# Layer 1 on each core: queries, choice of pairs and expert gather joined into one stage of two half-sets of heads

## The diff under test

`route_own`, `queries_own`, `top_pairs` and `gathered` become one function, `own_experts`, without meetings of the engines in between. The eight heads are handled as two parts of four. VectorE copies queries and scores of the first eight groups, ScalarE those of the last eight. VectorE chooses for the first four heads, then for the other four. GpSimd makes the complete expert number. After the first part the 64 experts of that part are turned and fetched, for tokens 0 to 13, into partitions 0 to 63 of the 14 ring buffers, with one indirect DMA per token; after the second part the other 64 rows of each go into partitions 64 to 127. A buffer's semaphore counts 32 for its first filling. Tokens from 14 on are fetched with one indirect DMA of 128 rows, as before. The `pick` functions take the number of heads and of the part's slots as arguments; layer 0 calls them with eight heads and computes what it did.

```diff
                 picks = eb("picks", [P, 3, P])
                 if last:
+                    ffn = eb("ffn", [P, D_MODEL])
                     with nc.sbuf_tensor("h3T", [P, KC, P], F32) as h3T:
                         normalise(nc, rows, h3T, modT, 16, PS, ident, 1, hrow=hrow)
-                        route_own(nc, D, layer, h3T, PS, ident, picks)
-                    ffn = eb("ffn", [P, D_MODEL])
-                    gathered(nc, D, hrow, picks, ffn[:], row_loaded[BUFS_DENSE:], PS, ident)
+                        own_experts(nc, D, layer, h3T, hrow, picks, ffn[:], row_loaded[BUFS_DENSE:], PS, ident)
                     finish(nc, D, layer, ffn, rows, gcol, PS, ident, 1)
                 else:
                     hh, hl = eb("hh", [P, KC, TOK], F32R), eb("hl", [P, KC, TOK], F32R)
@@ -2052,109 +2051,46 @@
 PICK_SEMS = "e_ready exp_ready compared seconds_step seconds_ready slots_ready slots_kept turned dve_step "
 
...
-def second_keys(pool, S, K, picks, nt):
+def second_keys(pool, S, K, slot_of, heads, joined):
 
     step = Chain(pool, S("seconds_step"))
 
     def seconds(t):
         one, first = K["one"][:], K["if"][t % 2]
         i2 = first[:].rearrange("p (h x) k -> p h x k", x=2)
-        sl = picks if t == nt - 1 else K["sl"]
+        sl = slot_of(t)
         pool.wait_ge(S("compared"), t + 1)
-        one4 = one.rearrange("p (h k) r -> p h k r", h=8)
+        one4 = one.rearrange("p (h k) r -> p h k r", h=heads)
         step(pool.tensor_tensor(one4, one4, bc(i2[:, :, 1, :], 2, TOPK), ALU.mult))
         for n in (8, 4):
             step(pool.tensor_tensor(one[:, :, 0:n], one[:, :, 0:n], one[:, :, n:2 * n], ALU.add))
         step(pool.tensor_tensor(one[:, :, 0:2], one[:, :, 0:2], one[:, :, 2:4], ALU.add))
-        if t and t < nt - 1:
+        if joined:
+            step(pool.tensor_tensor(sl[:, 1, :], one[:, :, 0], one[:, :, 1], ALU.add))
+            pool.wait_ge(S("slots_ready"), t + 1)
+            pool.tensor_tensor(sl[:, 1, :], sl[:, 1, :], sl[:, 0, :], ALU.add).then_inc(S("seconds_ready"), 1)
+            return
+        if t and t < NT - 1:
             pool.wait_ge(S("turned"), t)
         pool.tensor_tensor(sl[:, 1, :], one[:, :, 0], one[:, :, 1], ALU.add).then_inc(S("seconds_ready"), 1)
 
     return seconds
 
...
+        dve.tensor_tensor(K["one"][:], bc(hl[:, 1].rearrange("p h k -> p (h k)"), 2, TOPK), bc(numbers, 1, heads * TOPK), ALU.is_equal).then_inc(S("compared"), 1)
+        ch(dve.tensor_tensor(one, bc(hl[:, 0].rearrange("p h k -> p (h k)"), 2, TOPK), bc(numbers, 1, heads * TOPK), ALU.is_equal))
         ch(dve.tensor_tensor(one4, one4, bc(i2[:, :, 0, :], 2, TOPK), ALU.mult))
         ch(dve.tensor_reduce(sl[:, 0, :], one, AX, ALU.add))
+        if joined:
+            ch(dve.tensor_scalar(sl[:, 0, :], sl[:, 0, :], float(P), None, ALU.mult))
         dve.wait_ge(S("exp_ready"), t + 1)
         ch(dve.tensor_reduce(K["sum"][:], tv[:], AX, ALU.add))
         ch(dve.reciprocal(K["sum"][:], K["sum"][:]))
-        dve.tensor_tensor(sl[:, 2, :].rearrange("p (h k) -> p h k", h=8), tv[:], bc(K["sum"][:], 2, TOPK), ALU.mult).then_inc(S("slots_ready"), 1)
-
-    one = PS[:, 4:8, :].rearrange("p b (a r) -> p (b a) r", r=TOPK)
+        dve.tensor_tensor(sl[:, 2, :].rearrange("p (h k) -> p h k", h=heads), tv[:], bc(K["sum"][:], 2, TOPK), ALU.mult).then_inc(S("slots_ready"), 1)
+
+    one = PS[:, 4:4 + heads // 2, :].rearrange("p b (a r) -> p (b a) r", r=TOPK)
     numbers = PS[:, 3, 0:TOPK]
     ch(dve.tensor_copy(numbers, iota[:, 0:TOPK]))
...
+def own_experts(nc, D, layer, hT, hrow, picks, out, row_loaded, PS, ident):
+
+    BUFS, WB, PARTS, HEADS_IN = len(row_loaded), 4, 2, 4
+    GROUPS = 2 * HEADS_IN
+    HP = P // PARTS
+    with Phase(nc, PICK_SEMS + "k_loaded w0_loaded w1_loaded w2_loaded w3_loaded acc_ready q_dve q_act s_ready s_dve s_act kept index_ready rest_ready zeroed h_hi h_lo one_ready told dots "
+                   "gelu_ready weight_ready added") as ph:
+        S = ph.sem
+        K = pick_tiles(ph, HEADS_IN)
+        iota, scores, keys = ph.sb("iota", [P, P]), ph.sb("scores", [P, PARTS, GROUPS, P]), ph.sb("keys", [P, 16, P])
+        wt, qT = ph.sb("wqt", [P, WB, KC, P]), ph.sb("pqT", [P, 2, P])
+        number, index, gate = ph.sb("x_number", [P, P]), ph.sb("x_index", [P, P], U32), ph.sb("x_gate", [P, P])
+        raised, upper = ph.sb("x_raised", [HP, P]), ph.sb("x_upper", [HP, P], U32)
+        ring = ph.sb("x_ring", [P, BUFS, 2 * D_MODEL])
+        hi, lo = ph.sb("x_hi", [P, D_MODEL], F32R), ph.sb("x_lo", [P, D_MODEL], F32R)
+        one = ph.sb("x_one", [P, P], F32R)
+        dot, act_of = ph.sb("x_dot", [P, OWN]), ph.sb("x_act", [P, OWN])
+        spot = ph.sb("x_spot", [P, 2, 2 * OWN])
+        told = lambda n: PS[:, 2 * (n % 2):2 * (n % 2) + 2, :].rearrange("p b n -> p (b n)")
+        sums = PS[0:OWN, 4:6, :]
+        u_row = lambda n: ring[:, n % BUFS, 0:D_MODEL]
+        v_row = lambda n, c: ring[:, n % BUFS, D_MODEL + c * 512:D_MODEL + (c + 1) * 512]
+        score_bank = lambda g: 2 + 4 * (g % 2)
+
+        def slot_of(part):
+            return picks[:, :, part * HP:(part + 1) * HP]
+
+        def wait_kept(eng, name, g):
+            if g < GROUPS:
+                eng.wait_ge(S(name + "_dve"), g + 1)
+            else:
+                eng.wait_ge(S(name + "_act"), g - GROUPS + 1)
+
+        def wait_row(eng, n):
+            eng.wait_ge(row_loaded[n % BUFS], 16 * (n // BUFS + PARTS))
+
+        with nc.Block() as block:
+            @block.sync
+            def _(sp):
+                for g in range(16):
+                    if g >= WB:
+                        sp.wait_ge(S("acc_ready"), g - WB + 1)
+                    sp.dma_start(wt[:, g % WB], D["wq"][layer, g]).then_inc(S(f"w{g % WB}_loaded"), 16)
+                    if g == 0:
+                        sp.dma_start(keys[:], D["keys"][layer]).then_inc(S("k_loaded"), 16)
+                        sp.dma_start(iota[:], D["c_iota"]).then_inc(S("k_loaded"), 16)
+
+            @block.gpsimd
+            def _(pool):
+                seconds = second_keys(pool, S, K, slot_of, HEADS_IN, True)
+                pool.memset(spot[:], 0.0).then_inc(S("zeroed"), 1)
+                pool.memset(out, 0.0).then_inc(S("zeroed"), 1)
+                for part in range(PARTS):
+                    q = slice(part * HP, (part + 1) * HP)
+                    seconds(part)
+                    pool.wait_ge(S("kept"), 3 * part + 1)
+                    if part:
+                        pool.tensor_copy(upper[:], raised[:]).then_inc(S("index_ready"), 1)
+                        pool.wait_ge(S("index_ready"), part + 1)
+                    else:
+                        pool.tensor_copy(index[q], number[q]).then_inc(S("index_ready"), 1)
+                        pool.wait_ge(S("index_ready"), 1)
+                    for n in range(BUFS):
+                        where = (upper if part else index)[0:HP, n:n + 1]
+                        pool.indirect_dma_start(ring[q, n, :], None, D["puv"], bass.IndirectOffsetOnAxis(where, 0)).then_inc(row_loaded[n], 16)
+                pool.wait_ge(S("rest_ready"), 1)
+                for n in range(BUFS, OWN):
+                    pool.wait_ge(S("added"), n - BUFS + 1)
+                    pool.indirect_dma_start(ring[:, n % BUFS, :], None, D["puv"], bass.IndirectOffsetOnAxis(index[:, n:n + 1], 0)).then_inc(row_loaded[n % BUFS], 16)
+
+            @block.tensor
+            def _(pe):
+                def queries_of(g):
+                    pe.wait_ge(S(f"w{g % WB}_loaded"), 16 * (g // WB + 1))
+                    if g >= 2:
+                        wait_kept(pe, "q", g - 2)
+                    for k in range(KC):
+                        mm = pe.matmul(PS[:, g % 2, 0:P], wt[:, g % WB, k, :], hT[:, k, :], start=(k == 0), stop=(k == KC - 1))
+                    mm.then_inc(S("acc_ready"), 1)
+
+                def scores_of(g):
+                    wait_kept(pe, "q", g)
+                    if g >= 2:
+                        wait_kept(pe, "s", g - 2)
+                    pe.matmul(PS[:, score_bank(g), 0:P], qT[:, g % 2, :], keys[:, g, :], start=True, stop=True).then_inc(S("s_ready"), 1)
+
+                def turn(part):
+                    pe.wait_ge(S("slots_ready"), part + 1)
+                    pe.wait_ge(S("seconds_ready"), part + 1)
+                    rows = (part + 1) * HP
+                    for i in range(2):
+                        mm = pe.transpose(PS[0:rows, 6 + part, i * P:(i + 1) * P], picks[:, 1 + i, 0:rows], ident[:])
+                    if part:
+                        mm = pe.transpose(PS[0:HP, 6 + part, 2 * P:3 * P], picks[:, 1, HP:P], ident[:])
+                    mm.then_inc(S("turned"), 1)
+
+                def tell(n):
+                    if n >= 2:
+                        pe.wait_ge(S("dots"), n - 1)
+                    for c in range(2):
+                        for i, half in enumerate((hi, lo)):
```

(132 more changed lines are left out.)

83 lines of the change are left out of this document (removed).

## The program it belongs to

```python
def peer_ffn(h, wq, keys, u, v):
    q = (x @ wq).reshape(ntok, PEER_HEADS, 2, PEER_HALF)            # 8 heads, 2 halves of 128
    scores = jnp.einsum('nhpd,hpkd->nhpk', q, keys)                 # 128 keys per half
    sub_val, sub_idx = lax.top_k(scores, PEER_TOPK)                 # 16 of 128
    cand = sub_val[:, :, 0, :, None] + sub_val[:, :, 1, None, :]    # 16 x 16 pairs
    top_val, top_pos = lax.top_k(cand, PEER_TOPK)                   # 16 pairs per head
    e1 = take(sub_idx[:, :, 0], top_pos // PEER_TOPK)
    e2 = take(sub_idx[:, :, 1], top_pos % PEER_TOPK)
    expert = e1 * PEER_NKEYS + e2
    g = jax.nn.softmax(top_val, axis=-1)
    act = gelu(einsum('nd,nhkd->nhk', x, u[expert]))
    return einsum('nhk,nhkd->nd', g * act, v[expert])
```

## Where the time went without the edit

| | |
|---|---|
| time, median of 3 runs | 3243.31 us (3241.49 to 3251.97) |
| profiled execution | 3245.96 us |
| span of its slowest core, core 3 | 3244.2 us |
| spans of the 8 cores | 3204.4 to 3244.2 us |
| busy: PE, VectorE, ScalarE, GpSimd | 86%, 59%, 32%, 32% |
| core 3: queries of layer 1 | 2855.4 to 2897.5 us |
| core 3: choice of pairs | 2897.5 to 2943.4 us |
| core 3: gather, first to last dot product | 2953.0 to 3218.3 us |

### One profiled run, no edit

One profiled execution on the slowest core, in us unless ns is written; L12 is line 12 of the kernel. 1 busy time (PEld: TensorE's weight loads), 2 busy tenths in 40 slices (PEclk: granted clock), 3 DMA queues, 4 the chain that ended last, 5 costly groups with the idle time before them and its releaser, 6 DMA issues. The chain is left out here.

```text
span 3244.2 us, 55974 instructions; the slowest of 8 cores (3204.4 to 3244.2 us)
## 1 busy us (share of the span) xinstructions
PE 2800.3 (86%) x22564; PEld 2371.3 (73%) x22564; DVE 1917.2 (59%) x3915; ACT 1034.7 (32%) x1891; POOL 1039.1 (32%) x780
## 2 busy tenths in 40 slices
PE   5997999766998786999999999986997997546997
PEld 3896888653898776989888888973896886342443
DVE  4633554546398994777777777776523545345333
ACT  2333443221343352333333333332424432101111
POOL 2331001123666782333333333326331012004331
PEclk8998999768899898999999999996777997667998
DMA  6620000120454368999999999956610001236997
GB/s 206 241 92 20 3 3 3 35 98 13 151 157 143 143 234 283 305 302 303 298 312 298 305 304 300 301 191 241 234 53 20 3 3 35 97 118 215 338 337 269
DMA packets 178712, 568.30 MB, mean 175 GB/s; under 512 B 16406, under 2 KB 88214, under 8 KB 154136
## 3 DMA queue, kind: packets, MB, share of 16 engines
q1 hardware_dynamic: 128344, 336.12, 32.5%
q0 software_dynamic: 49536, 226.51, 19.9%
q10 hardware_dynamic: 576, 2.10, 0.2%
HBM read 527.94 MB, written 36.73 MB: 174 GB/s over the span
## 5 line engine op out<-in xcount | busy, mean ns | idle before, releaser
L2584 PE MATMUL PS<-hh,uh 128*128 128x384 f32 x768 | 260.1, 339 | 8.2 <-DVE ul L2669 8.1
L2738 POOL DMA_INDIRECT x_ring<-pu,x_index x128 | 164.6, 1286 | 308.8 <-DVE x_dot L2765 289.6
L2595 PE MATMUL PS<-vh,wh 128*128 128x512 f32 x768 | 239.1, 392 | 27.8 <-DVE wl L2696 27.8
L2584 PE MATMUL PS<-hh,ul 128*128 128x384 f32 x768 | 259.5, 338 | 0.0
L2584 PE MATMUL PS<-hl,uh 128*128 128x384 f32 x768 | 259.2, 337 | 0.0
L2738 POOL DMA_INDIRECT x_ring<-pv,x_index x128 | 151.9, 1187 | 318.2 <-DVE ffn L2771 281.2
L2676 DVE TENSOR_TENSOR vl<-v,vh 128x1024 fp32r<-128x1024 f32 x128 | 156.9, 1226 | 149.2 <-ACT vh L2621 135.2
L2595 PE MATMUL PS<-vh,wl 128*128 128x512 f32 x768 | 238.1, 391 | 0.0
L2595 PE MATMUL PS<-vl,wh 128*128 128x512 f32 x768 | 238.0, 391 | 0.0
L2846 DVE CUSTOM_DVE_ANT_0 x_ring<-x_ring,PS 128x1024 f32<-128x1024 f32 x88 | 107.5, 1222 | 164.8 <-DMA x_ring<-puv,x_index 162.2
L597 POOL TENSOR_TENSOR w_lo<-w_raw,w_hi 128x1024 fp32r<-128x1024 f32 (+2 forms) x44 | 132.1, 3003 | 217.3 <-ACT w_hi L668 217.3
(11 more groups left out here) (519 smaller groups left out, 7198.5 us busy)
## 6 DMA issues: line engine op xcount, KB each, us to landing
v<-pv SPq DMA_DIRECT2D x32, 2048.0 KB
u<-ut SPq DMA_DIRECT2D x96, 512.0 KB, 5.2
wts<-v SPq DMA_DIRECT2D x12, 2048.0 KB, 6.7
g<-wts SPq DMA_DIRECT2D x32, 768.0 KB
rows<-w_mod SPq DMA_DIRECT2D x22, 1024.0 KB, 6.9
w_raw<-w_ch SPq DMA_DIRECT2D x36, 512.0 KB, 4.7
wm<-w_mod SPq DMA_DIRECT2D x18, 1024.0 KB, 7.9
s_raw<-wq SPq DMA_DIRECT2D x32, 512.0 KB, 3.6
```

The source lines that it names most:

```text
L2584: mm = pe.matmul(PS[:, 6 + h % 2, 0:TD], wt[:, h % 2, k, :], x[:, k, 0:TD], start=(n == 0), stop=(n == 3 * KC - 1))
L2595: mm = pe.matmul(PS[:, 2 * o + c, :], wt[:, t % 2, toks], x[:, t % 2, c * 512:(c + 1) * 512], start=(t == 0 and n == 0), stop=(t == P - 1 ...
L2738: pool.indirect_dma_start(W["ring"][:, b, :], None, D["pu" if n < P else "pv"], where).then_inc(W["row_loaded"][b], 16)
```

## Timing with the edit

| | before | after |
|---|---|---|
| time, median of 7 runs each | 3243.31 us | 3226.51 us |
| span of the slowest core | 3244.2 us (core 3) | 3221.2 us (core 5) |
| hrow to the last dot product, mean of 8 cores | 365.2 us | 356.4 us |

What follows compares the result with a forecast made beforehand. Core 3 was taken as bound in turn by TensorE with weight loads, VectorE alone, then the gather's DMA at 343 GB/s. From 3243 us, 20 us saved by the earlier fetch less 2 us gave 3225 us, range 3208 to 3237.

Steps and rivals of the forecast that it cites:

- Start of the fetch: Layer 1 choice on core 3: VectorE starts at about 2883 instead of 2898, first half-rows are issued near 2910, against 2945.66.
- The second halves: Fetch of the other four heads' rows on core 3: issued near 2935, against 2945.66 for the whole fetch before.
- The rate of half transfers: Gather of the first 14 tokens: 64-row transfers run at 250 GB/s, take 59 us, in place near 2973, 20 us saved.
- The strongest way to the other side: Gather: half-transfers at half of 343 GB/s need 86 us, end at 3000, 7 us later: 3250; slower given 0.04.
- GpSimd and VectorE beside each other: During the early fetch: descriptors and VectorE get in each other's way, 2 us off the saving.

## Looking back

### Why the prediction came out right, and which of its terms was wrong

**The time.** The forecast was 3225 us, in a range of 3208 to 3237, as a saving of 18 us; the median was 3226.5, 16.8 less than before. The agreement is closer than the reasoning deserves, and in part luck. From the moment at which ScalarE writes the normalised row of layer 1 (`hrow`) to the last dot product, as the mean of the eight cores, the changed stage took 365.2 and 365.7 us in two profiles of the kernel before and 356.4 and 355.5 in two of the changed one: 9.5 us less. The rest of the 16.8 lies mostly in the part ahead of the stage, where no line differs and which took 689.0 us in the first profile before and 681.1 in the one after; with both kernels profiled again it was 677.7 before and 685.6 after. That is chance of the runs. The change itself is worth some 9 us, half of what was forecast.

**Start of the fetch: right.** It was forecast that VectorE could choose for four heads once eight of sixteen score blocks are kept, that half a choice takes 23 us, and that the first fetch would be issued some 36 us sooner. As the mean of the cores the first early fetch (the 64 experts per token that four heads have chosen, for the first 14 tokens) came 57.0 us after hrow, against 91.5 before: 34.5 us sooner. Half a choice took 23.9 us on the slowest core (2866.8 to 2890.7). The second halves were to be issued some 11 us sooner than the whole fetch before; they came 86.0 us after `hrow`, 5.4 us sooner, as VectorE was held up on four cores (below).

**The rate of half transfers: right mechanism, wrong size.** This was the step that failed. The prediction saw that a transfer of 64 rows fills only half of the partitions, gave 212 GB/s as one bound (half of the best rate in the trace, 424) and 343 as the other, and took 250, so that the first 14 tokens need 59 us. It was 206 to 210 GB/s, on every core and all the time: 70 us. A value between two bounds was a compromise between two mechanisms, of which only one was at work; the trace of before held the number of the right one, and the prediction had worked out what follows from it, 10 us saved instead of 20. With a fetch only of whole rows, started 11 us sooner by its own figures, the joined stage would have saved as much; that comparison was not made.

**Main cause of the outcome.** The early fetch starts the stream of expert rows 34.5 us sooner, and the 14.68 MB of the first 14 tokens, moved as transfers of 64 rows, take 70.2 us instead of 42.8 at 343 GB/s, which gives 27.4 us back. What stays, 7 us and a little from some us at 424 GB/s just behind them, is less than the joined stage gives without it: with nothing fetched early, and 128 rows in every transfer, the stage took 353.6 us, some 12 less than before, and the kernel 3227.7 us. So the gain comes from the joined stage. In that run VectorE began to choose 29.6 us after `hrow` instead of 44.7, and the fetch was issued 51.8 us after that instead of 46.8, the price of choosing in two halves; so the fetch started 10 us sooner. The early fetch took a part of the gain away, 2 to 3 us. What leaving out the meetings of the engines gives was not measured by itself.

**What the price hangs on.** It is the partitions that are written. The same 14 transfers of 64 rows, put into partitions 32 to 95 instead of 0 to 63, ran at 386 to 403 GB/s. With every second one on the other side they ran at 220 to 229. Put into the kernel before, after the choice, transfers into 0 to 63, with all compute engines idle beside them, and then into 64 to 127 again ran at 202 to 210 and made the stage 25 us longer. Neither their size or number nor the work beside them explains it. The Trainium skill, in "SBUF — State Buffer", section "Door 1: The DMA port swizzle (why `[64,N]` ≈ `[32,N]`)", says that partitions 0 to 63 reach only 8 of the 16 ports by which DMA enters SBUF, with an asymptote of about 218 GB/s against 436 for all, and that bit 6 of the partition number picks which of a cluster's two ports is used. The measured 206 to 210 and 386 to 403 agree with it; by its table 32 to 95 touch all 16.

**The strongest way to the other side.** It was that half transfers would run at half of 343 GB/s, 172, and the kernel take 3250. They ran at half of the 424 GB/s seen at best, not at half of 343. The 343 is another limit, and the rows tie it to the neighbouring core, though no run was made for it: in the kernel before and in the joined one without the early fetch, of each pair (0 and 1, 2 and 3, 4 and 5, 6 and 7) the core that fetched first started at 403 to 428 GB/s and the second, 13 to 29 us behind, at 325 to 341. Half transfers at 206 to 210 stay under that limit. The 386 to 403 of partitions 32 to 95 were measured with the neighbour hardly fetching; with both at work it was not tried.

**GpSimd and VectorE beside each other: put too small, and free here.** 2 us were put down for descriptors and VectorE getting in each other's way. On four of the eight cores the second choice took 7 to 11 us longer beside the early fetch (31.5 to 35.5 us between the two first issues, 24.5 on the others). It cost nothing here, since the first halves need 35 us in any case: the stage took 354.0 to 357.7 us on those four and 354.8 to 359.5 on the others.

### What to carry to other kernels

Before you split a transfer to start it earlier, ask which partitions each piece fills: the lower or upper 64 alone ran here at 206 to 210 GB/s, half of the 424 seen at best, and a piece that starts 34 us sooner can pay 27 of them back. A block of 64 that lies across partition 64 ran at 386 to 403 GB/s; the rest, as two blocks of 32, then needed twice as many issues and ran at 232, so count those too. And ask what the other parts of a change give alone: here the joined stage, with whole rows and no early start, was the better kernel by its stage. Measure a change of a few tenths of a per cent by its stage, from a fixed point ahead of it, on all cores: here the whole time said 17 us where the stage, twice, said 9.5.

### What was not expected of the hardware

**A hold-up of VectorE during the early fetch.** On core 3 of the changed kernel VectorE was busy for 1 us in 5 where it had work, and most of the waits are put down to nothing that the profile shows ("issue"). Windows of core 3, then its waits from 2884 to 2912 (us in total, times, longest):

```profile
2889.00:2894.00 5.00, 0.00 (x0) 0.00 (x0) 3.95 (x29) 0.00 (x0) 3.81 (x5) 0.50 1.01 210
2894.00:2899.00 5.00, 0.00 (x0) 0.00 (x0) 1.07 (x10) 0.00 (x0) 3.92 (x5) 0.50 1.00 206
2899.00:2904.00 5.00, 0.00 (x0) 0.00 (x0) 0.77 (x6) 0.00 (x0) 1.20 (x2) 0.50 1.00 205
```

```profile
DVE k_cand L2110 <- issue: 7.2, 7, 1.5
DVE k_mark L2099 <- DMA g<-wts: 2.4, 1, 2.4
```

It strikes cores 0 to 3 in both profiles of the changed kernel and with the early transfers on alternating sides, cores 4 to 7 with the early transfers across the middle, and none where nothing is fetched early (80.6 to 83.1 us from `hrow` to the first fetch on all eight). In the run across the middle it cost something: the stage took 353 to 363 us on the cores it struck and 340 to 345 on the others. It begins while GpSimd issues and outlasts its issues, of which the last starts at 2899.6 on core 3. What holds the instructions back was not found, and no run was made for it.

**Alternating sides gain 8%.** Successive transfers into opposite halves ran at 220 to 229 GB/s instead of 206 to 210; why no more was not found. The Trainium skill, in "SBUF — State Buffer", section "Can I just issue two DMAs to hit both halves?", has 6% for two such transfers, and the 6 to 11% measured here on the eight cores lie at it and somewhat above. It also says that only a transfer over all 128 partitions hits all 16 ports, and there the measurement decides otherwise: transfers into the 64 partitions 32 to 95 ran at 386 to 403 GB/s, which 8 ports at about 218 could not give.
